# A block scan with 128x128 states, and query and key copies placed ahead of the gates

### What is the reference?

```python
def frame_step(state, inp):
    r_t, w_t, k_t, v_t, kk_t, a_t = inp
    sa = jnp.einsum('bhij,bhj->bhi', state, -kk_t)
    state = (state * w_t[:, :, None, :] + sa[..., None] * (kk_t * a_t)[:, :, None, :]
             + v_t[..., None] * k_t[:, :, None, :])
    return state, jnp.einsum('bhij,bhj->bhi', state, r_t)
...
# mLSTM: gates
g = g.reshape(B, S, 4, MLSTM_HEADS).astype(jnp.float32) + b_gates.astype(jnp.float32)
...
bc = jnp.cumsum(chunks(jax.nn.log_sigmoid(f_pre)), axis=-1)
```

### What was edited?

The state becomes a 128x128 block for each pair of heads, with its off-diagonal quarters set to zero by a factor `blk_ones` (ones in the two diagonal 64x64 blocks). Products with the state take all 128 rows, and the sums of the next state and the state's part of the outputs are one product for each pair where they were two. `next_state` adds over 128 columns a pair, and multiplies by the decay and by `blk_ones` in one instruction for each pair. In the first block, copies 2 to 5 stand ahead of the gate chain, and copies 6 and 7 behind its two directions.

```diff
-        S2 = at("S2", [P, NPAIR, RN], F32, A0 + 47104)
+        S2 = at("S2", [P, NPAIR, P], F32, A0 + 47104)
...
                         if c:
-                            mm(dst, CR[rows, q, c, 0, :], S2[rows, q, :], start=True, stop=True)
+                            mm(dst, CR[:, q, c, 0, :], S2[:, q, rows], start=True, stop=True)
                         last = mm(dst, PK[:, c, h2, q, 0:64], UV[:, c, q, rows], start=(c == 0), stop=True,
                                   skip_group_check=True)
...
                     for q in range(NPAIR):
-                        for h2 in range(2):
-                            rows = slice(64 * h2, 64 * h2 + 64)
-                            last = mm(PS[rows, 2, q * 64:(q + 1) * 64], BKT[:, c, q, rows], UV[:, c, q, rows], start=True,
-                                      stop=True)
+                        last = mm(PS[:, 2, q * P:(q + 1) * P], BKT[:, c, q, :], UV[:, c, q, :], start=True, stop=True)
                     last.then_inc(sem("su_mm"), 1)
                 if c:
                     for q in range(NPAIR):
-                        for h2 in range(2):
-                            rows = slice(64 * h2, 64 * h2 + 64)
-                            mm(PS[rows, 1, q * 64:(q + 1) * 64], S2[rows, q, :], CR[rows, q, c, 1, :], start=(q == 0),
-                               stop=True, skip_group_check=True)
+                        mm(PS[:, 1, q * 64:(q + 1) * 64], S2[:, q, :], CR[:, q, c, 1, :], start=(q == 0), stop=True,
+                           skip_group_check=True)
...
-            qk_copy(2)
+            for m in range(2, 6):
+                qk_copy(m)
             wait("log_act", 3)
...
-                qk_copy(3 + d)
+                qk_copy(6 + d)
...
-            for m in range(5, 8):
-                qk_copy(m)
...
-                sums = PS[:, 2, 0:NPAIR * RN].rearrange("p (q n) -> p q n", n=RN)
+                sums = PS[:, 2, :].rearrange("p (q n) -> p q n", n=P)
                 if c:
                     link(V.tensor_tensor(sums, S2[:, :, :], sums, ALU.add))
                     wait("y_mm", c + 1)
-                V.tensor_tensor(S2[:, :, :], sums, GL[:, :, c:c + 1].broadcast_to([P, NPAIR, RN]), ALU.mult).then_inc(
-                    sem("s_ready"), 1)
+                for q in range(NPAIR):
+                    last = V.scalar_tensor_tensor(S2[:, q, :], sums[:, q, :], GL[:, q, c:c + 1], blk_ones[:, :],
+                                                  ALU.mult, ALU.mult)
+                last.then_inc(sem("s_ready"), 1)
```

### Where does the old version spend its time?

One profiled execution on the slowest core, in us unless ns is written; L12 is line 12 of the kernel. 1 busy time (PEld: TensorE's weight loads), 2 busy tenths in 40 slices (PEclk: granted clock), 3 DMA queues, 4 the chain that ended last, 5 costly groups with the idle time before them and its releaser, 6 DMA issues.

```text
span 1447.9 us, 28679 instructions
## 1 busy us (share of the span) xinstructions
PE 1408.1 (97%) x9470; PEld 1230.7 (85%) x9470; DVE 912.2 (63%) x1958; ACT 872.8 (60%) x1496; POOL 777.2 (54%) x350
## 2 busy tenths in 40 slices
PE   7899999999999999989999999999999999999997
PEld 6778888888897766879999999999998888888886
DVE  3474882214754622444999649999977766555555
ACT  5375775446656635566666768888874544444443
POOL 6775899877756412877999977676750000000000
PEclk9999999999999978999999999999999999999999
DMA  5533555545443311654555545665568776655552
GB/s 207 187 126 117 189 196 201 186 163 184 147 145 132 108 42 33 214 185 151 194 170 188 176 173 190 200 196 185 190 199 303 267 251 236 204 189 190 190 191 97
DMA packets 75353, 256.65 MB, mean 177 GB/s; under 512 B 8472, under 2 KB 8856, under 8 KB 75032
## 3 DMA queue, kind: packets, MB, share of 16 engines
q1 hardware_dynamic: 64192, 231.76, 47.1%
q10 hardware_dynamic: 11096, 24.00, 4.7%
HBM read 244.72 MB, written 11.01 MB: 177 GB/s over the span
## 4 chain that ended last, share of the span: by engine, by line
PE 47%; POOL 8%; issue 6%; DVE 2%; DMA 1%; ACT 1%; POOLq 0%; DVEq 0%; ACTq 0%; SPq 0%
PE PS L1079 42%; POOL WL L403 7%; PE PS L1642 2%; DMA stage<-gates_rest 1%; DMA RAW<-weights 1%; PE PS L1416 1%; PE PS L1483 0%; PE PS L1482 0%; PE PS L1425 0%; DVE XS L2265 0%; DVE WL L2433 0%; PE PS L1437 0%; PE PS L1494 0%; PE PS L1418 0%; ACT WH L462 0%
## 5 line engine op out<-in xcount | busy, mean ns | idle before, releaser
L403 POOL TENSOR_TENSOR WL<-RAW,WH 128x1024 fp32r<-128x1024 f32 x306 | 753.3, 2474 | 290.6 <-ACT WH L462 210.6
L1079 PE MATMUL PS<-XHL,WH 128*128 128x256 f32 x2528 | 465.8, 286 | 8.2 <-DVE qkT L1773 4.0
L953 ACT CAST WH<-RAW 128x1024 fp32r<-128x1024 f32 x252 | 264.4, 1050 | 246.8 <-PE PS L1079 218.6
L1079 PEld LDWEIGHTS PS<-XHL,WH 128*128 128x128 f32 x2528 | 396.7, 193 | 15.0 <-issue 7.4
L1079 PE MATMUL PS<-XHL,WL 128*128 128x256 f32 x1264 | 359.4, 284 | 0.0
L462 ACT CAST WH<-RAW 128x1024 fp32r<-128x1024 f32 x184 | 191.3, 1047 | 116.0 <-PE PS L1079 106.5
L1079 PEld LDWEIGHTS PS<-XHL,WL 128*128 128x128 f32 x1264 | 244.3, 193 | 0.0
L2433 DVE TENSOR_TENSOR WL<-RAW,WH 128x1024 fp32r<-128x1024 f32 x128 | 156.8, 1225 | 123.3 <-ACT WH L953 123.0
L1079 PE MATMUL PS<-WH,CL 128*128 128x512 f32 x512 | 202.6, 396 | 0.0
L1079 PE MATMUL PS<-WL,CH 128*128 128x512 f32 x512 | 200.5, 392 | 0.0
L1079 PE MATMUL PS<-WH,CH 128*128 128x512 f32 x512 | 199.4, 389 | 0.2 <-DVE CL L2412 0.2
(11 more groups left out here) (407 smaller groups left out, 1996.5 us busy)
## 6 DMA issues: line engine op xcount, KB each, us to landing
RAW<-weights SPq DMA_DIRECT2D x438, 512.0 KB, 3.6
gates_rest<-stage ACTq DMA_DIRECT2D x32, 272.0 KB, 4.5
stage<-gates_rest ACTq DMA_DIRECT2D x32, 272.0 KB, 4.3
H<-x SPq DMA_DIRECT2D x2, 512.0 KB, 4.7
LG<-rows ACTq DMA_DIRECT2D x2, 512.0 KB, 6.8
LB<-rows ACTq DMA_DIRECT2D x2, 512.0 KB, 8.5
x<-H ACTq DMA_DIRECT2D x1, 1024.0 KB, 3.9
HY<-x ACTq DMA_DIRECT2D x1, 1024.0 KB, 14.1
```

The costliest lines, as they stand in the source:

```text
L403: nc.gpsimd.tensor_tensor(WL[:, slot, :], RAW[:, slot, :], plain(WH[:, slot, :]), ALU.subtract).then_inc(w_lo, 1)
L953: nc.scalar.copy(WH[:, slot, :], RAW[:, slot, :]).then_inc(w_hi, 1)
L1079: last = mm(dst, a, b, start=start and k == 0, stop=stop and k == len(pairs) - 1)
```

### How long did it take before?

| what | value |
|---|---|
| time, median of 3 | 1443.6 us (1440.44 to 1443.73) |
| the profiled execution's own time | 1449.63 us |
| its span | 1447.9 us |
| PE busy | 1408.1 us (97%) |
| PEld busy | 1230.7 us (85%) |
| DVE busy | 912.2 us (63%) |
| ACT busy | 872.8 us (60%) |
| POOL busy | 777.2 us (54%) |
| mean granted TensorE clock | 0.984 of full speed |

### What happened to the run time?

The kernel now needs 1.2% less time.

| kernel | median us (range) | runs |
|---|---|---|
| before | 1443.66 (1440.44 to 1447.97) | 4 |
| after | 1427.58 (1427.18 to 1429.13) | 4 |

The ratio is 0.9876, 95% interval 0.9849 to 0.9903: faster by 16.1 us. The profiled execution of after took 1427.18 us, with a span of 1425.4 us and a mean granted clock of 0.993. That of before took 1449.63 us, more than its median, at 0.984: the two traces differ by 22.5 us of span, more than the medians do.

A forecast was written before the change was run, and what follows sets the result against it. TensorE was taken to set the pace in both places changed. Savings of 6.6 (products), 6 (clock) and 5.5 (start), less 0.6 for the sums, gave 17.5 us: 1426 us, range 1419 to 1436.

The forecast's parts named there:

- Denser products in the state input: Scan, three state inputs: 128 rows in both products, 0.05 to 0.06 us a record, saves 2.2 us three times, 6.6.
- The clock behind these stretches: Behind each state input, granted clock stays up instead of near 1.2 GHz: 2.8 us each, 8.5 in all, counted 6.
- The 128-column sums: Scan: the 128-column state sums cost about 0.2 us three times, 0.6 us in the sum.
- The wider state update on VectorE: Scan: the wider update runs beside TensorE's work for the other heads and should stay hidden.
- The start: Copies ahead of the first gate chain remove TensorE's 3.96 us wait, low clock behind it: 4 to 6.8 us, counted 5.5.
- The slower end that was named, 1449 us: Longer state update delays next head's maximum, clock stays low, gate chain starts behind copies: about 1449 us; chance slower 0.03.

### Why was the prediction right, and where its terms were off?

The time fell by 16.1 us, from 1443.66 to 1427.58 us, where 17.5 us and 1426 us were forecast. The main cause is that TensorE lost time where products over 64 rows and over 128 rows alternated: 32 records in alternation took 4.1 us, and the granted clock often fell behind them. With the products of the kernel before merely reordered, so that the row count changes once, they took 1.2 to 1.3 us and the kernel took 13.2 us less; with the scan part of the change alone 12.0 us less; with the copies alone 2.9 us less, with an interval that reaches from 6 us to nothing.

- *Denser products in the state input, forecast 6.6 us.* Right in kind, sized too small: in the trace they save 9.2 us (from 4.26, 4.11 and 4.11 to 1.08 us each). The step that failed is the price of a record, taken as 0.05 to 0.06 us, with the upper end in the sum; it is 0.034 us over the stretch (1.08 us for 32) once both products use 128 rows and 64 columns. The 0.04 us that the kernel before showed for a run of a single shape was the better guide. Even that was above it, since such a run of 16 takes 0.61 us with one change of shape in it: its records start in pairs, 0.058 us from pair to pair, which is 0.47 us for the eight pairs. In alternation they start singly, the two records of one product 0.107 us apart and the first of the other shape 0.15 us later. So the alternating products lost the start in pairs as well as time at each change; that the pairs are the products of two heads, which fill different halves of the output partitions, is an inference from the order of the records, and no run separates the two losses. "TensorEngine Tiling (Array Packing)" of the Trainium skill, section Tiling Modes, says that changing the tiling mode, not just the tile, drains the engine. The traces agree that a change costs time: 4.1 against 1.25 us for the same 32 records is about 0.2 us for each of the 14 changes that the reordering takes away, the lost start in pairs included.

- *The clock behind these stretches, forecast 8.5 us at most and counted as 6.* The mechanism held, though not every time: with one alternating stretch put back, the granted clock fell to 0.50 (the 1.2 GHz level) for 6.8 us behind that one and stayed at 1.00 behind the two dense ones. In the two traces the stretches behind the state inputs shrink by 2.9, 3.1 and 2.8 us, 8.8 in all. In the medians it is worth less, since the fall did not come every time: in the traced execution with the old scan and the moved copies, one of the three stretches was followed by no fall and another by a short one. The old kernel's 17 executions accordingly spread from 1440.2 us (mean clock 0.993) to 1450.3 us (0.984), while the six with the new scan and the old copies lie within 1433.3 and 1435.9. Fastest against fastest, 1440.2 and 1433.3 us at mean clocks of 0.993 and 0.992, leaves 6.9 us, about what the products alone give (9.2 less the 1.6 of the next point). The medians' 12.0 us are then 7 us of products and some 5 us of clock; this split is worked out, not measured by itself. "TensorE: Matmul & The Clock Gate" of the Trainium skill, section "Part 1: The HAM clock gate", has the throttled level as the default that activity releases. The traces agree in that the fall came behind stretches of slow products and not behind dense ones, though PE showed as 100% busy in both.

- *The 128-column sums, forecast 0.6 us.* They cost some 1.6 us: 0.6 us in each of two chunks and about 0.45 in the first. The step that failed is the price of a record again: products that fill 128 columns took 0.11 us a record, while the 64-column ones they replaced took 0.04 us, so that half the records cost more than all of them did. In the trace of the mere reordering, which leaves the sums alone, a chunk accordingly takes 10.9 us where it takes 11.1 with the 128-column state. In the medians the two can't be told apart (1432.99 against 1434.20 us, ranges that overlap).

- *The wider state update on VectorE, forecast hidden.* It was: the multiplications went from 0.42 to 1.13 us, and PE has no wait in the three chunks.

- *The start, forecast 4 to 6.8 us and counted as 5.5.* The wait of 3.96 us and the low clock behind it are gone, and a landmark behind this part comes 5.5 us earlier, measured from the first product that both kernels share. That the gate chain "starts nearly when it did" held (35.64 against 34.41 us), but it ended at 56.4 instead of 47.2 us, which the forecast had not seen. It cost TensorE little, since the value products were still running until 63.5 us, but not nothing: ScalarE waited 4.44 us for the chain ahead of its next weight conversions, GpSimd then 3.28 us for these, and TensorE at last 0.44 us for GpSimd, at 60.53 us. By time, the copies alone were inconclusive. The kernel with the new scan took 1434.20 us with the old copies and 1427.58 us with the new, 6.6 us, though measured in different jobs. That the jobs agree is suggested by the kernel with one alternating stretch put back: 1434.16 us in the later job, in one execution, less the 6.1 us that its trace is longer in the scan, is 1428.1 us.

- *The slower end that was named, 1449 us,* did not come about: the clock stayed up and TensorE did not wait for the update.

That the sum came so near is partly luck, since the misses nearly cancel: 2.6 us too little for the products, 1 us too little for the cost of the sums, and about 1 us too much for the clock as the medians have it. With these put right the sum would be 18.1 us; the kernel after lies 18.6 us below the median of the 17 executions of before in the later job, and 16.1 below that of the four in its own. What stays open is what exactly decides whether the clock falls behind a given slow stretch, and how much of the 2.9 us of the copies alone is chance; the clock behind the old wait was 0.68 over 8.8 us in the trace of the kernel before, but 0.80 over 8.4 us in that of the new scan with the old copies.

### What carries over to other kernels?

When small products alternate between 64 and 128 rows, put all of one kind first, or give both the same row count: here 32 records fell from 4.1 to 1.1 or 1.2 us. Look behind such a stretch for a lower granted clock, which cost about as much again in the trace (8.8 us) and about half of that in the medians, and at the spread of the times, since the one profiled execution may have caught every fall. Before joining two 64-column products into one of 128 columns, price both from rows: here eight joint records took 0.9 us where sixteen separate ones took 0.6.

### What was not expected of the hardware?

Short VectorE steps of the gate chain, on 4 partitions, took many times longer while GpSimd was working. The same two lines in the kernel before, and then in the kernel after, the second direction of the chain (timeline of DVE):

```profile
43.99 0.41 DVE L1798 TENSOR_TENSOR GA<-GR,GA 4x256 f32<-4x256 f32 x1
44.44 0.68 DVE L1799 TENSOR_TENSOR_SCAN GA<-GA 4x256 f32<-4x256 f32 x1
```

```profile
47.35 2.44 DVE L1794 TENSOR_TENSOR GA<-GR,GA 4x256 f32<-4x256 f32 x1
49.83 2.77 DVE L1795 TENSOR_TENSOR_SCAN GA<-GA 4x256 f32<-4x256 f32 x1
```

GpSimd in the kernel before and then in the kernel after:

```profile
35.40 7.57 POOL L403 TENSOR_TENSOR WL<-RAW,WH 128x1024 fp32r<-128x1024 f32 x3 [3.05 <-ACT WH L462]
48.03 2.40 POOL L403 TENSOR_TENSOR WL<-RAW,WH 128x1024 fp32r<-128x1024 f32 x1 [5.06 <-ACT WH L462]
```

```profile
36.17 18.63 POOL L403 TENSOR_TENSOR WL<-RAW,WH 128x1024 fp32r<-128x1024 f32 x7 [3.05 <-ACT WH L462]
```

Before, GpSimd stood still from 42.97 to 48.03 us, and the chain's steps took 0.41 and 0.68 us there: TensorE had stopped and freed no weight buffer, so that ScalarE waited 8.40 us for it ahead of the conversion that GpSimd needed. After, GpSimd makes low halves without a pause until 54.8 us, about 2.7 us each, and each step lasts about as long as one of them. The chain takes 20.8 us instead of 12.8. So the faster TensorE made the chain 8 us longer; no run takes GpSimd's work away by itself, so this rests on the timelines. A copy of one PSUM and one SBUF input took 0.42 us amid the same GpSimd work (at 42.08 us after). "SBUF — State Buffer" of the Trainium skill, section "SBUF: two separate sides", says that a VectorE operation with two SBUF inputs and a GpSimd operation that reads SBUF exclude each other on a shared port pair for a whole instruction; the durations here agree.
